# Two own-token units moved between the recurrence's channel pairs, and the memory's norm taken from one layout

## The chip, the cores and the metric

One Trainium2 chip; the program runs on 8 cores at once, each with its own 128 of the 1024 tokens. The time is that of the slowest core, in device microseconds. A core has TensorE (PE, products), VectorE (DVE), ScalarE (ACT), GpSimd (POOL) and SyncE (SP, which issues most DMAs); each works through its own queue in order, and semaphores tie them together.

## The reference, cut to what matters

```python
h = rmsnorm(x, norm_pre_mix)                       # (1024, 1024), then one projection of h, split:
lru_x, lru_y, hq, hf, hi, hg, ca, cg, gate_logits = split(h @ w_in)
# A: RG-LRU: conv(4) of lru_x, block-diagonal gates, scan over tokens, times gelu(lru_y)
a = exp(min(-8 * sigmoid(xc @ wa + ba) * softplus(-lam), -1e-6))
y_lru = scan(a, xc * sigmoid(xc @ wx + bx) * sqrt(1 - a * a)) * gelu(lru_y)
# B: HGRN2: forget gates from hf, keys 1 - f, values hi, query silu(hq), output gate silu(hg)
# C: conformer: (ca * sigmoid(cg)), depthwise conv(31), layernorm, silu
gates = sigmoid(gate_logits)                       # three of them: G0, G1, G2
mixed = (gates[0] * (y_lru @ B0) + gates[1] * (y_hgrn @ B1) + gates[2] * (y_conf @ B2)) @ w_mix_out
x = x + rmsnorm(mixed)
mem_n = rmsnorm(mem, mem_norm_g)                   # 256 memory tokens
k, v = split(mem_n @ wkv)                          # then cross-attention and a squared-ReLU MLP
```

## The kernel before

A core computes the branches for its 128 tokens from a history of 1024 (the tokens before its own, padded). Channels lie on the partitions in 8 blocks of 128. Each fp32 operand is split in a high part and a low part of TensorE's reduced fp32 form, and a product is three (high high, high low, low high).

Weights come in 220 tiles of 128 x 1024 (512 KB). `weight_order` (L66) fixes one order for all of them, and with it the order of SyncE's loads, of ScalarE's high parts (`high_to`, L1370: w_hi, a copy) and of VectorE's low parts (`low_to`, L800: w_lo, a subtraction into the place of w_raw). `place_tiles` (L118) gives each tile one of 8 slots; a load waits until PE has used the tile that had the slot, which in this part is the one eight places earlier. The lines `ahead(name)` on ScalarE and `before(name)` on VectorE say up to which tile the engine makes parts before it goes on with its own work; a tile's w_hi or w_lo thus stands at a fixed place among that engine's other instructions.

Names of the tiles: LX is lru_x (8 blocks of channels, 48 products over 1024 tokens each, `lru_inputs`, L398), CG and CA the conformer's (32 short products a block), GW the gates of a pair of blocks (48), F the forget gates of a head (48, `forget`, L415), LY lru_y, G0, G1, G2 the gate logits, B0, B1, B2 the branch projections, HQ and HG query and output gate (each a unit of 8 tiles, 6 products a tile, own tokens only), VH the values (4 tiles hold a half; a group of 24 products per block of tokens, `values`, L505, beside one tile of HQ or G2), K and MV the memory's keys and values, MIX the output projection.

The order around the change. Four pairs of blocks, b = 0 to 3: CG, CA for both blocks, LX for the next pair's first block, GW b, LX for its second; the last pair has F 0 in LX's place. In a pair VectorE makes the low parts of the conv's result (lxc_lo), the conformer's inputs (`conv_inputs`), w_lo, the evacuation of LX (`lru_out`), then lga and lgx, conv (`lru_conv`, L901), ltanh, the scan of each block, and the next block's evacuation and conv; ScalarE makes lxc_hi, w_hi, the gates lgx and lga (Sigmoid), tanh, exp, square, root. Behind the last pair: LY, F 1, G0, B0, then F 2 to F 4, VH and HQ. B0 needs y0 = h_own * gelu(LY), split in y0_hi (ScalarE) and y0_lo (VectorE), and `yg` is turned on PE for it, in the middle of G0. For each head VectorE evacuates F (`forget_evacuate`, L923), waits for two sigmoids of ScalarE, computes the gates (`forget_gates`, L933) and a scan (`forget_scan`, L944); the conformer's conv(31) is 248 short instructions (`conv_units`, L1038) laid between.

The memory, behind HG and beside G1: `mem_rows` (token layout) and `memT` (channel layout) are both loaded, 1 MB each, by ScalarE's queue; ScalarE squares mem_tok with a sum along its rows, the root is taken in two columns, spread by a diagonal and a product with ones (in G1, k = 6), and K's results are scaled with it (`memory_out`).

Of the kernel before, what the change touches and what calls it, by code (L numbers as in the profile page):

```python
# [158 lines left out]
def build(nc, xT, x_own, memT, mem_rows, wall, params, gains, carry_in, masks, ident_in, out):  # L159
    with ExitStack() as ctx:  # L160
# [53 lines left out]
        gsig0 = row("gsig0", 11, [P, D])  # L214
# [101 lines left out]
        def _(pe):  # L316
# [98 lines left out]
            def forget(h):  # L415
                if h == 0:
                    pe.wait_ge(S["lx_evac"], KB - 1)
                elif h == 1:
# [1379 lines left out]
```

## Time and profile before

| | before |
|---|---|
| median of the runs | 741.73 us (741.12 to 742.33) |
| the profiled execution | 740.3 us |
| its span, slowest core | 738.5 us (cores 732.1 to 738.5) |
| PE, DVE, ACT busy | 94%, 82%, 56% |

An engine's row in a timeline gives its start, its length, and in brackets the idle time before it with what ended that. Idle time of PE counts most here, as it is busy for nearly the whole span; a window's busy time, taken from its length, gives the idle time of a stage. PEclk is the granted share of TensorE's full clock, 2.4 GHz.

### The profile page before, as it was taken

The page shows a single profiled execution, that of the slowest core. Times are in us where ns is not written, and L with a number is a line of the kernel's source. Part 1 is how long each engine was busy: PE and PEld are TensorE (multiplying, and loading weights), DVE is VectorE, ACT ScalarE, POOL GpSimd, SP SyncE. Part 2 cuts the span into 40 slices and gives each one's busy share as a digit, 9 for nine tenths or more (in the row PEclk, how much of TensorE's full clock was granted, in tenths as well). Part 3 has the DMA queues.
Part 4 walks back from the last instruction along what each step waited for, and adds up shares of the span by engine and source line. Part 5 has one row for each costly group of instructions (what it writes and reads, how often), then busy time and mean ns, then how long its engine had stood idle before and what let it go on. Part 6 is the DMA issues. An engine that isn't in the chain of part 4 may idle for free.

```text
span 738.5 us, 8691 instructions; the slowest of 8 cores (732.1 to 738.5 us)
## 1 busy us (share of the span) xinstructions
PE 694.5 (94%) x3442; PEld 580.6 (79%) x3442; DVE 605.9 (82%) x867; ACT 413.7 (56%) x501; POOL 2.3 (0%) x6
## 2 busy tenths in 40 slices
PE   7999989999998999999999999979889999899996
PEld 6787868989876788788878889858687777778774
DVE  5989798898988899995599597869787646799986
ACT  4825856576796753223424112598555756676774
POOL 1000000000000000000000000000000000000000
PEclk9999999999999999999999999999999999999999
DMA  8740330414084911223312113799999837899970
GB/s 239 251 151 29 88 112 29 142 58 141 31 256 139 308 65 58 66 78 98 130 41 99 58 57 119 257 313 288 328 345 319 281 108 265 276 313 337 330 249 28
DMA packets 37032, 127.11 MB, mean 172 GB/s; under 512 B 3968, under 2 KB 5248, under 8 KB 36992
## 3 DMA queue, kind: packets, MB, share of 16 engines
q1 hardware_dynamic: 34096, 120.08, 49.8%
q10 hardware_dynamic: 2896, 6.48, 2.8%
q8 instruction: 27, 0.44, 0.2%
q14 instruction: 13, 0.11, 0.1%
HBM read 126.02 MB, written 0.52 MB: 171 GB/s over the span
## 4 chain that ended last, share of the span: by engine, by line
PE 57%; DVE 26%; ACT 11%; issue 4%; DMA 2%; ACTq 0%; DVEq 0%
PE ps L318 16%; PE ps L320 16%; PE ps L319 16%; DVE w_lo L779 10%; ACT w_hi L1355 3%; PE ps L539 2%; PE ps L495 2%; PE ps L344 2%; DVE lxc L906 1%; DVE f_all L947 1%; DVE conv L1046 1%; DVE zc L785 1%; DMA par<-params 1%; DVE tok L785 1%; DVE f_all L937 1%
## 5 line engine op out<-in xcount | busy, mean ns | idle before, releaser
L779 DVE TENSOR_TENSOR w_lo<-w_raw,w_hi 128x1024 fp32r<-128x1024 f32 x220 | 257.9, 1219 | 49.5 <-ACT w_hi L1355 49.3
L1355 ACT ACTIVATE w_hi<-w_raw 128x1024 fp32r<-128x1024 f32 x218 | 216.1, 1050 | 19.3 <-DMA w_raw<-wall 14.4
L318 PE MATMUL ps<-h_both,w_hi 128*128 128x512 f32 x256 | 101.4, 396 | 5.4 <-DVE w_lo L779 3.6
L320 PE MATMUL ps<-h_both,w_lo 128*128 128x512 f32 x256 | 100.5, 393 | 0.0
L319 PE MATMUL ps<-h_both,w_hi 128*128 128x512 f32 x256 | 100.3, 392 | 0.0
L318 PE MATMUL ps<-w_hi,h_both 128*128 128x512 f32 x224 | 90.3, 403 | 9.7 <-DVE w_lo L779 9.7
L320 PE MATMUL ps<-w_hi,h_both 128*128 128x512 f32 x224 | 87.7, 391 | 0.0
L319 PE MATMUL ps<-w_lo,h_both 128*128 128x512 f32 x224 | 87.7, 391 | 0.0
L318 PE MATMUL ps<-w_hi,a_hi 128*128 128x512 f32 x144 | 58.8, 408 | 6.5 <-DVE w_lo L779 2.5
L1046 DVE SCALAR_TENSOR_TENSOR conv<-u_conf,par,conv 128x128 f32<-128x128 f32 x240 | 64.2, 345 | 0.0
L318 PEld LDWEIGHTS ps<-h_both,w_hi 128*128 128x128 f32 x256 | 48.5, 189 | 16.2 <-DVE w_lo L779 2.9
L318 PEld LDWEIGHTS ps<-w_hi,h_both 128*128 128x128 f32 x224 | 42.2, 188 | 21.4 <-DVE w_lo L779 13.4
L320 PE MATMUL ps<-w_hi,a_lo 128*128 128x512 f32 x144 | 57.5, 400 | 0.0
L319 PE MATMUL ps<-w_lo,a_hi 128*128 128x512 f32 x144 | 57.4, 399 | 0.0
L320 PEld LDWEIGHTS ps<-h_both,w_lo 128*128 128x128 f32 x256 | 48.4, 189 | 10.3
L319 PEld LDWEIGHTS ps<-h_both,w_hi 128*128 128x128 f32 x256 | 48.5, 190 | 9.8
L1393 ACT ACTIVATE v_tok<-ps,small 128x512 f32<-128x512 f32 x14 | 9.6, 688 | 71.7 <-PE ps L320 71.7
L320 PEld LDWEIGHTS ps<-w_hi,h_both 128*128 128x128 f32 x224 | 42.3, 189 | 9.3
L319 PEld LDWEIGHTS ps<-w_lo,h_both 128*128 128x128 f32 x224 | 42.3, 189 | 8.0
L318 PEld LDWEIGHTS ps<-w_hi,a_hi 128*128 128x128 f32 x144 | 27.9, 193 | 15.4 <-DVE w_lo L779 4.7
L344 PE MATMUL ps<-h_both,w_hi 128*128 128x316 f32 x128 | 33.6, 348 | 0.5 <-DVE w_lo L779 0.5
L320 PEld LDWEIGHTS ps<-w_hi,a_lo 128*128 128x128 f32 x144 | 27.8, 193 | 6.2
(265 smaller groups left out, 1174.5 us busy)
## 6 DMA issues: line engine op xcount, KB each, us to landing
w_raw<-wall SPq DMA_DIRECT2D x220, 512.0 KB, 6.8
x_sb<-xT SPq DMA_DIRECT2D x3, 1024.0 KB, 15.7
x_sb<-xT SPq DMA_DIRECT2D x2, 512.0 KB, 9.0
mem_tok<-mem_rows ACTq DMA_DIRECT2D x1, 1024.0 KB, 8.4
mem<-memT ACTq DMA_DIRECT2D x1, 1024.0 KB, 7.8
gain_hgrn<-gains ACTq DMA_DIRECT2D x1, 512.0 KB, 5.0
gain_post_mix<-gains ACTq DMA_DIRECT2D x1, 512.0 KB, 8.7
x_now<-x_own ACTq DMA_DIRECT2D x1, 512.0 KB, 8.7
```

What stands on the lines that cost most here:

```text
L318: nc.tensor.matmul(to, ahi, bhi, start=start, stop=False)
L319: nc.tensor.matmul(to, ahi, blo, start=False, stop=False)
L320: return nc.tensor.matmul(to, alo, bhi, start=False, stop=stop)
L344: nc.tensor.matmul(to[:, 0:2 * CT], whi[:, w], h_both[:, :, k, T - CT:], start=k == 0, stop=False)
L495: mm = nc.tensor.matmul(bank(1)[:, h * 64:(h + 1) * 64], k_own[:, h], right, start=True, stop=True)
L539: mm = nc.tensor.matmul(bank(0)[:, cols], k_tok[:, tb, hh], v_tok[:, tb, cols], start=tb == 0, stop=tb == HB - 1)
L779: return v.tensor_tensor(to, full, hi.bitcast(F32), ALU.subtract)
L785: return v.tensor_tensor(to, a, b, ALU.mult)
L906: ins = v.scalar_tensor_tensor(lxc[:, p], lxb[p][:, j:j + T], pc(c, LRU_W + j), lxc[:, p], ALU.mult, ALU.add)
L1046: ins = v.scalar_tensor_tensor(conv[:, c], src, pc(c, CONF_W + j), conv[:, c], ALU.mult, ALU.add)
L1355: return a.activation(to, x, ACT.Copy, scale=scale)
L1393: return a.activation(to, x, func, scale=by)
```

## The change

- LY stands in pair 1, between LX 4 and GW 1, and G0 in pair 2, between LX 6 and GW 2, both in banks 2 and 3; ScalarE moves their results out (yg unchanged by gelu, gsig0 with its sigmoid) ahead of the pair's gates, and LX 5 and LX 7 wait for that. Gelu is applied later in place.
- Behind GW 3 come F 1, the turns of yg, F 2, B0 (in banks 4 and 5), F 3, F 4, with the key turns one or two steps later. VectorE's conv products and w_lo around the forget gates are laid out anew.
- `mem_rows` is no longer loaded. The squares of the channel layout (one activation of 2048 columns) are added in three steps on VectorE, summed by a product with ones behind K 2, and root and last step are taken on 256 columns; two small turns bring the columns for MV. m_diagonal and the square sums of mem_tok go.

The core of the diff ("..." where lines are left out):

```diff
+PAIR_OWN = (None, "LY", "G0")
+PAIR_LOWS = (0, 4, 4, 0)
...
-            order += [("LX", 2 * b + 2), ("GW", b), ("LX", 2 * b + 3)]
-    order += [("F", 0), ("GW", KB // 2 - 1)] + [("LY", k) for k in range(KB)] + [("F", 1)]
-    order += [(unit, k) for unit in ("G0", "B0") for k in range(KB)]
-    order += [("F", h) for h in range(2, 5)] + [("VH", q) for q in range(4)] + [("HQ", k) for k in range(KB)]
+            order += [("LX", 2 * b + 2)] + ([(PAIR_OWN[b], k) for k in range(KB)] if b else []) + [("GW", b), ("LX", 2 * b + 3)]
+    order += [("F", 0), ("GW", KB // 2 - 1), ("F", 1), ("F", 2)] + [("B0", k) for k in range(KB)]
+    order += [("F", h) for h in range(3, 5)] + [("VH", q) for q in range(4)] + [("HQ", k) for k in range(KB)]
...
 # TensorE
+                    if b:
+                        pe.wait_ge(S["lx_evac"], 2 * b + 2)
+                        own_tokens(PAIR_OWN[b], 2, 3)
...
+            forget(1)
             pe.wait_ge(S["lx_evac"], KB)
-            own_tokens("LY", 2, 3)
-            forget(1)
...
-            own_tokens("G0", 4, 5, gelu_turn)
+            pe.wait_ge(S["gelu_done"], 1)
+            turn(2, blocks_of(yg), S["yg_turned"])
+            forget(2)
             pe.wait_ge(S["y0_split"], 1)
-            tokens("B0", (bank(2), bank(3)), y0_hi, y0_lo)
+            tokens("B0", (bank(4), bank(5)), y0_hi, y0_lo)
...
-            for h in range(2, 5):
+            for h in range(3, 5):
                 forget(h)
-            values(0, "HQ", lambda tb: keys_turn(3 + tb) if tb < 2 else None)
+            keys_turn(2)
+            values(0, "HQ", lambda tb: keys_turn(3 + tb // 2) if tb in (0, 2) else None)
...
             for c in range(K_FIRST):
                 memory_keys(c)
+            pe.wait_ge(S["m_paired"], 3)
+            nc.tensor.matmul(bank(7)[:, 0:M], ones_f[:], mem_sq[:, 0], start=True, stop=True).then_inc(S["m_spread"], 1)
             pe.wait_ge(S["y2_split"], 1)
             pe.wait_ge(S["gate1_done"], 1)
...
 # VectorE
+                if PAIR_LOWS[b]:
+                    before((PAIR_OWN[b], PAIR_LOWS[b]))
                 for c in both:
                     lru_low(c)
...
             def gated_lru():
-                before(("G0", 4), 1)
...
-                before(("G0", 6), 1)
+                before(("B0", 3), 1)
                 dve.wait_ge(S["y0_hi_done"], 1)
                 low(y0_lo[:], yl[:], y0_hi[:]).then_inc(S["y0_split"], 1)
-                before(("F", 2), 1)
+                before(("F", 3), 1)
...
             gated_lru()
             forget_evacuate(1)
+            conv_units(8)
+            forget_gates(1)
             merge_first()
-            forget_gates(1)
             forget_scan(1)
             before(("F", 4), 1)
-            conv_units(8)
-            forget(2, next_low(("VH", 0)))
-            forget(3, next_low(("VH", 3)))
+            forget(2, lambda: conv_units(8))
+            before(("VH", 3), 1)
+            forget(3, lambda: conv_units(4))
             before(("HQ", 0), 1)
             forget(4, next_low(("HQ", 1)))
             for k in range(KB):
                 before(("HQ", k), 1)
-                conv_units(15)
+                conv_units(14)
...
+            before(("K", 1), 1)
+            dve.wait_ge(S["m_squared"], 1)
+            for i, w in enumerate((4, 2, 1)):
+                if i:
+                    dve.wait_ge(S["m_paired"], i)
+                add(mem_sq[:, 0:w], mem_sq[:, 0:w], mem_sq[:, w:2 * w]).then_inc(S["m_paired"], 1)
...
+            before(("B2", 2), 1)
+            dve.wait_ge(S["m_rt"], 1)
+            newton(m_r[:], m_half[:], bank(7)[:, 0:M], 1.0 / D).then_inc(S["m_read"], 1)
...
 # ScalarE
-                        ahead(("LY", 0) if b + 1 == KB // 2 else ("LX", 2 * b + 3))
+                        ahead((("LX", 3), ("LY", 6), ("G0", 6), ("GW", 3))[b])
...
-                ahead(("CA", 2 * b + 3) if b + 1 < KB // 2 else ("LY", 4))
+                ahead(("CA", 2 * b + 3) if b + 1 < KB // 2 else ("F", 1))
+                if b == 1:
+                    act.wait_ge(S["r_tok_ready"], 1)
+                    wait_tile(("LY", KB - 1))
+                    scaled(yg[:], bank(2, 2), r_own).then_inc(S["ly_moved"], 1)
+                elif b == 2:
+                    wait_tile(("G0", KB - 1))
+                    scaled(gsig0[:], bank(2, 2), r_own, ACT.Sigmoid).then_inc(S["gate0_done"], 1)
...
                 if b == 3:
-                    ahead(("G0", 1))
+                    act.wait_ge(S["ly_moved"], 1)
+                    a.activation(yg[:], yg[:], ACT.Gelu_apprx_tanh).then_inc(S["gelu_done"], 1)
+                    ahead(("B0", 2))
...
+            a.activation(mem_sq[:], mem[:], ACT.Square).then_inc(S["m_squared"], 1)
...
             ahead(("B2", 0))
+            act.wait_ge(S["m_spread"], 1)
+            rsqrt(m_r[:], m_half[:], bank(7)[:, 0:M], 1.0 / D).then_inc(S["m_rt"], 1)
             wait_tile(("G1", KB - 1))
             scaled(gsig1[:], bank(0, 2), r_own, ACT.Sigmoid).then_inc(S["gate1_done"], 1)
```

## Rows read from the trace of the kernel before

**Rows 1.** The page: span, then each engine's busy us, share and instructions.
```profile
span 738.5 us, 8691 instructions; the slowest of 8 cores (732.1 to 738.5 us)
PE 694.5 (94%) x3442; PEld 580.6 (79%) x3442; DVE 605.9 (82%) x867; ACT 413.7 (56%) x501; POOL 2.3 (0%) x6
```

**Rows 2.** Waits of PE: who for whom, us in total, times, longest.
```profile
PE ps L318 <- DVE w_lo L779: 25.2, 24, 4.1
```

**Rows 3.** Windows: stretch, length, busy (instructions) of PE, PEld, DVE, ACT, POOL, PEclk, DMA, GB/s.
```profile
86.38:202.97 116.59, 113.57 (x578) 97.67 (x577) 104.87 (x105) 75.21 (x86) 0.00 (x0) 0.99 0.29 91
202.97:253.85 50.88, 46.23 (x202) 36.34 (x201) 43.29 (x42) 38.85 (x40) 0.00 (x0) 1.00 0.74 227
481.31:535.95 54.64, 46.77 (x236) 38.73 (x235) 43.73 (x56) 42.56 (x60) 0.00 (x0) 0.97 0.96 311
...
108.60:112.30 3.70, 3.65 (x9) 2.92 (x10) 3.70 (x5) 3.01 (x4) 0.00 (x0) 0.55 0.00 0
...
253.20:291.10 37.90, 37.90 (x179) 31.55 (x178) 35.41 (x49) 17.19 (x18) 0.00 (x0) 1.00 0.29 99
...
253.20:310.40 57.20, 56.55 (x267) 46.73 (x265) 53.55 (x91) 22.95 (x26) 0.00 (x0) 1.00 0.26 87
```

**Rows 4.** PE's timeline: GW 1, F 1, G0 0, HQ 2, G1 3, K 0, B2 0.
```profile
108.65 0.55 PE L318 MATMUL ps<-lxc_hi,w_hi 128*128 128x512 f32 x1 [3.02 <-DVE w_lo L779]
...
214.84 0.39 PE L318 MATMUL ps<-h_both,w_hi 128*128 128x512 f32 x1
...
225.72 0.39 PE L318 MATMUL ps<-w_hi,h_both 128*128 128x512 f32 x1
...
310.45 0.50 PE L318 MATMUL ps<-w_hi,h_both 128*128 128x512 f32 x1 [0.70 <-DVE w_lo L779]
...
490.31 0.50 PE L318 MATMUL ps<-w_hi,h_both 128*128 128x512 f32 x1 [4.07 <-DVE w_lo L779]
...
503.08 0.39 PE L318 MATMUL ps<-mem_hi,w_hi 128*128 128x256 f32 x1 [0.83 <-DVE w_lo L779]
...
511.82 0.40 PE L318 MATMUL ps<-w_hi,y_hi 128*128 128x512 f32 x1
```

**Rows 5.** VectorE's timeline: pair 1, the last scan, thirty conv products.
```profile
99.34 3.93 DVE L906 SCALAR_TENSOR_TENSOR lxc<-lxb,par,lxc 128x1024 f32<-128x1024 f32 x3
...
103.19 2.44 DVE L779 TENSOR_TENSOR lxc_lo<-lxc,lxc_hi 128x1024 fp32r<-128x1024 f32 x2
...
107.37 2.35 DVE L779 TENSOR_TENSOR w_lo<-w_raw,w_hi 128x1024 fp32r<-128x1024 f32 x2
...
224.94 2.29 DVE L1008 TENSOR_TENSOR_SCAN lga<-ldec,lgx 128x1024 f32<-128x1024 f32 x1
...
301.29 7.96 DVE L1046 SCALAR_TENSOR_TENSOR conv<-u_conf,par,conv 128x128 f32<-128x128 f32 x30
```

**Rows 6.** ScalarE's timeline: w_hi in pair 1, last lga, roots, memory square, gate 1.
```profile
107.73 3.88 ACT L1355 ACTIVATE w_hi<-w_raw 128x1024 fp32r<-128x1024 f32 x4
...
113.29 1.12 ACT L1463 ACTIVATE lgx<-ps,par 128x1024 f32<-128x1024 f32 x1 [1.68 <-PE ps L320]
...
203.35 1.11 ACT L1463 ACTIVATE lga<-ps,par 128x1024 f32<-128x1024 f32 x1
...
216.01 2.01 ACT L1475 ACTIVATE lsq<-ltanh 128x1024 f32<-128x1024 f32 x2
...
479.55 1.05 ACT L1566 ACTIVATE mem_tok<-mem_tok 128x1024 f32<-128x1024 f32 x1
...
504.56 1.28 ACT L1393 ACT_TABLE_LOAD   x1
505.85 1.11 ACT L1393 ACTIVATE gsig<-ps,small 128x1024 f32<-128x1024 f32 x1
```

**Rows 7.** Weight loads issued from 203.0 to 215.5 us: their line, and landing times.
```profile
L1711 SPq DMA_DIRECT2D w_raw<-wall x9: 327/328/328, 203.2 to 215.0; - x9
...
DMA to landing us min/median/max: 3.6/7.5/8.0
```

More of the change, by code:

```diff
@@ L156, in wait, with build @@
         self.eng.wait_ge(self.sem, value)
-def build(nc, xT, x_own, memT, mem_rows, wall, params, gains, carry_in, masks, ident_in, out):
+def build(nc, xT, x_own, memT, wall, params, gains, carry_in, masks, ident_in, out):
     with ExitStack() as ctx:
@@ L213, in build @@
         y0_hi, y0_lo = row("y0_hi", 12, [P, KB, OWN], F32R), row("y0_lo", 10, [P, KB, OWN], F32R)
-        gsig0 = row("gsig0", 11, [P, D])
+        gsig0 = row("gsig0", 19, [P, D])
         f_own, k_own = row("f_own", 0, [P, HEADS, OWN]), row("k_own", 1, [P, HEADS, OWN])
@@ L249, in build @@
         x_gain = row("x_gain", 9, [P, D])
-        mem, mem_tok = row("mem", 0, [P, KB, M]), row("mem_tok", 12, [P, MT, D])
+        mem, mem_sq = row("mem", 12, [P, KB, M]), row("mem_sq", 6, [P, KB, M])
         mem_hi, mem_lo = row("mem_hi", 2, [P, KB, M], F32R), row("mem_lo", 0, [P, KB, M], F32R)
-        m_r, m_diagonal = row("m_r", 10, [P, M]), row("m_diagonal", 8.5, [P, M])
+        m_r, m_half = row("m_r", 10, [P, M]), row("m_half", 8.5, [P, M])
         turn_scale = row("turn_scale", 10.5, [P, OWN])
@@ L657, in tokens_by_half @@
                         mm.then_inc(S["half_done"], 1)
+            pe.wait_ge(S["m_read"], 1)
+            for t_ in range(MT):
+                mm = nc.tensor.matmul(bank(7)[:, 480 + 2 * t_:482 + 2 * t_], m_r[:, t_ * P:(t_ + 1) * P], ident[:, 0:2], start=True, stop=True)
+            mm.then_inc(S["m_turned"], 1)
             for c in range(K_FIRST, K_THEN - 1):
                 memory_keys(c)
+            pe.wait_ge(S["m_tok_ready"], 1)
+            pe.wait_ge(S["k_evac"], 3)
             turn_halves(6, macc, S["macc_done"])
@@ L964, in _ @@
                     conv_inputs(c)
-                before(("LY", 0) if last else ("LX", 2 * b + 3), 1)
+                before(("GW", b) if last else ("LX", 2 * b + 3), 1)
                 for c in both:
@@ L969, in _ @@
                 if last:
-                    before(("LY", 4), 1)
+                    before(("F", 1), 1)
                     forget_evacuate(0)
@@ L984, in _ @@
                             lru_conv(2 * b + 2)
-                        before(("LY", 5) if last else ("LX", 2 * b + 4) if b < 2 else ("F", 0), 1)
+                        before(("F", 2) if last else ("LX", 2 * b + 4) if b < 2 else ("F", 0), 1)
                 if b == 0:
@@ L996, in _ @@
                         if p == 0:
-                            before(("F", 1), 1)
+                            before(("B0", 0), 1)
                         else:
@@ L1009, in _ @@
                     if last:
-                        before(("G0", p), 1)
+                        before(("B0", p + 1), 1)
                 if not last:
@@ L1471, in _ @@
                     if b == 3 and p == 0:
-                        ahead(("F", 1))
+                        ahead(("B0", 0))
                 for p in range(2):
@@ L1514, in values_out @@
                     if tb == 0:
+                        if g == 0:
+                            forget(4)
                         keys_out(3 + 3 * g)
@@ L1525, in _ @@
             keys_out(0)
-            for h in range(2, 5):
-                ahead(("HQ", h - 2))
-                forget(h)
-                if h < 4:
-                    keys_out(h - 1)
+            forget(2)
+            ahead(("VH", 3))
+            keys_out(1)
+            forget(3)
+            keys_out(2)
             ahead(("HQ", 2))
@@ L1561, in _ @@
             a.activation(flat(o_sq), bank(4, 2), ACT.Square).then_inc(S["o_squared"], 1)
-            act.dma_start(mem[:], memT.rearrange("(k p) m -> p k m", p=P)).then_inc(S["mem_in"], 16)
             ahead(("G1", 2))
-            act.wait_ge(S["mem_tok_in"], 16)
-            for t_ in range(MT):
-                ins = a.activation(mem_tok[:, t_], mem_tok[:, t_], ACT.Square, accum_out=col("m_s", MT)[:, t_:t_ + 1])
-            done(ins)
             act.wait_ge(S["ct_mean"], 1)
```

72 lines of the change are left out of this document (28 added, 44 removed).

## The prediction

> **What bounds the kernel now.** I read the page's busy shares first [rows 1]. TensorE (PE) is busy 94% of 738.5 us, VectorE 82%: the first bound leaves 44 us of idle time, and the second is close behind it. The waits of PE [rows 2] say what the idle time is: 25.2 us of it ended with a w_lo, the low half of a weight tile. Each tile goes DMA, w_hi on ScalarE, w_lo on VectorE, then PE; so PE waits where ScalarE's or VectorE's queue has something else ahead of a tile. Then the windows [rows 3], by stage: the three pairs from 86 to 203 (3.0 us of PE idle), the stretch behind the last gates (4.7), the stage of G1, K, B2 and B1 (7.9). VectorE's own idle time in the first is 11.7 us. The single waits stand in PE's timeline [rows 4]: 3.02 ahead of GW 1, 0.70 ahead of HQ 2, 4.07 ahead of G1 3, 0.83 ahead of K 0. After the 3.02 the granted clock was 0.55 over 3.7 us [rows 3], 0.45 of it lost, some 1.6 more.
>
> PE's work does not change but for four tiny products, so the sum is made of waits: those removed and those put in. Tile prices come from [rows 4]: F is 214.84 to 225.72 = 10.9 us, 48 products, so a tile of LY, G0 or B0 (6 products) is 1.36 and a unit of eight 10.9; a head's VH group (24) is 5.4; K 0 to K 2 take 8.7.
>
> **Pair 1 (LY ahead of GW 1).** LX 4 ends at 105.6 (108.65 less 3.02). VectorE ends the conv of channel 3 at 103.2 [rows 5]; then it makes LY 0 to 3 (1.14 each, from two in 2.35), to 107.8, the two lxc_lo (2.4), conv inputs (1.8, what lies between lxc_lo's end and 107.37) and LY 4, ready at 113.1. PE ends LY 3 at 105.6 + 5.4 = 111.1 and waits 2.1. LY 4 to 7 and half of GW 1 take 10.9, to 124.0. ScalarE, in order, makes seven w_hi up to CA 5 (0.96 each, four in 3.88) [rows 6], then moves yg (1.0), then the gate lgx (1.1) that PE's second half of GW 1 needs. CA 5's slot comes free with LY 5, about 116.1; landing takes 6 to 7.5 us [rows 7], so lgx is done near 125.8: 1.8 more. New waits 3.9, old 3.0 + 1.6 + 0.3 for the start: **-1.0**. Ends: -4.9 if every wait goes, +1.6 if the clock falls as well. SyncE's queue waits for slots in order: LY 7's load stands behind LX 4's slot, GW 1's behind LY 0's (issued 107, needed as w_lo by 117.6), LX 5's behind LY 1's; landing in 4 to 8 us they are in time. LX 5 and LX 7 now wait for yg and gsig0 to leave banks 2 and 3: done 6 us and more before PE comes there, as these stand ahead of the gates on ScalarE.
>
> **Pair 2 (G0 ahead of GW 2).** There was no wait here. VectorE is in time now (pair 1 has moved PE by LY's 10.9, VectorE by 8.3). But ScalarE must make the w_hi of G0 7, GW 2, LX 7, CG 6, CA 6, CG 7, CA 7, then gsig0, then lgx. These seven slots come free every 1.36 us from LX 6's end, as in the burst of nine issues from 203.2 on, whose landings took 3.6, in the median 7.5, at most 8.0 us [rows 7]. CA 7 is issued 0.2 + 6 x 1.36 = 8.4 after LX 6 and lands at +15.9; w_hi, gsig0 and lgx make +19.0. PE has G0 (10.9) and half of GW 2 (5.4), +16.3. **+2.7**; ends 0 (each lands in 3.6) and +4.3 (with a half-speed spell).
> The Trainium skill, DMA: Bandwidth & Descriptors, section Where 436 GB/s comes from, gives a core about 358 GB/s of HBM when both cores of a pair stream: an estimate of 1.5 us for a tile of 512 KB and 10.3 for seven, where the row has 8.2 + 7.5 = 15.7 from the first issue. By that rate CA 7 would land with little delay, which is rival 3; the trace does not agree.
>
> **Behind the last gates.** Of the cover LY, F 1, G0 only F 1 stays, and F 2 joins. F 1 now follows GW 3 directly and needs the last lga, done at 204.5 [rows 6], 1.5 after GW 3's end (the windows' border at 203.0 [rows 3]); LY covered that before, and uncovered it costs the 1.5. It ends at 215.4. ScalarE's roots end at 218.0 [rows 6]; with three w_hi fewer ahead of them now (LY 6, LY 7 and F 1 become B0 0) 216.1; then gelu with its table load (1.28 + 1.11, as the gate's [rows 6]): 218.6, PE waits 3.1, turns yg (0.85), and F 2 ends at 230.4. VectorE ends the last scan (old 227.2 [rows 5]) at 225.4, 1.8 earlier as two w_hi on ScalarE are gone from its chain, then B0 2, yl (1.3), waits for y0_hi and B0 3 (both queued on ScalarE behind yl), makes B0 3 and y0_lo (y0_hi 1.0, w_hi 1.0, two passes 2.4): 232.3. PE waits 2.0; queued behind y0_lo on VectorE is all of the next part. New 6.6; old 50.9 less 32.6 for three units, 10.9 for F 1 and 0.9 for the turn: 6.5. **+0.1**.
>
> **The forget gates.** From y0_lo on PE and VectorE start together, so this does not hang on the tail. PE: B0, F 3, F 4, three key turns (0.7 each), VH 0: 10.9 + 21.8 + 2.1 + 5.4 = 40.2 until it needs HQ 0. VectorE, up to its z of head 1: four B0 and F 3 (5.7), and 1.6 for F 3's w_hi, whose slot B0 0 frees; it frees no earlier than PE starts B0. From z of head 1 to HQ 0 the old trace has 37.9 [rows 3]; less F 3's w_lo (1.1), plus 12 more conv products (3.2, from 30 in 8.0 [rows 5]), less 1.5 of waits that these fill: 38.5. Together 45.8 to 46.3: before, four VH and HQ tiles and LY, G0 lay spread ahead; now forget(2) and forget(3) are as late on VectorE while PE has F 2 behind it. PE waits 5.9. Then VectorE needs 18.8 to HQ 2 (57.2 less 37.9 [rows 3], two conv products fewer); PE has 14.5 of work (HQ 0, HQ 1, VH 1, VH 2, a key turn): 4.3. Old: 0.7 + 0.2. **+9.3**, and after a wait of 4.3 a half-speed spell, as after the 3.02, **+1.6**. From HQ 3 on VectorE spends 4.9 a tile, PE 6.8: nothing more. Ends: +4 to +12.
>
> **Memory.** ScalarE loses two squares of mem_tok (1.05 each [rows 6]), so G1 3 comes 2.2 earlier. It gains one square of 2048 columns (some 1.9, twice a 1024-wide pass) ahead of G1 6 and 7; K 0 starts 1.4 earlier, 501.7, and K 2 ends at 510.4. Then comes a new round trip: the product with ones (0.45), on ScalarE root and square over 256 columns (some 0.9), the sigmoid table (1.28 [rows 6]) and gate 1 (1.11), which before was done at 507: B2 starts at 514.2 against 511.8 [rows 4]. B2 1 to 7's w_hi queue behind that gate, and VectorE has the root's last step, k_mem and y1_lo among their w_lo: its last B2 tile is ready 11.4 after B2 0, and PE ends B2 at 527.7 against 522.7. With the turn of m_r, four small products (0.4): **+5.4**. y1_hi now waits for mem_lo, which ends (500.1) before K 0's w_hi ahead of y1_hi does: nothing. The one load left is issued where mem_tok's was, by ScalarE, and lands well before mem_hi. The 1 MB load less is worth two tiles of DMA, which runs full here (0.96 share [rows 3]); it brings the tiles earlier, but PE comes later than they do, so I give it nothing. Ends: -1 (the root hidden) to +8.
>
> **Sum.** -1.0 + 2.7 + 0.1 + 9.3 + 1.6 + 5.4 = +18.1. The profiled execution took 740.3 (its span, 738.5, and 1.8 around it): 758.4. The runs' median, 741.73, is 1.4 above it, inside the range.
>
> **The rivals.**
> 1. VectorE is not late in the forget stage (its waits there are shorter than I put them): 758.4 - 9.3 - 1.6 = 747.5. For: only 5.9 us decide. Against: all its terms are measured.
> 2. The root is hidden: gate 1 ready when K 2 ends; memory -1: 752. Against: PE itself waits for the gate behind that product.
> 3. The burst lands at 3.6 each; pair 2 is free: 755.7. Against: [rows 7].
> 4. The other side: sixteen w_lo (18.2 us) fall into VectorE's 11.7 us of waits in the pairs, and since VectorE paces PE up to HQ 2, all up to there comes up to 11.7 earlier: 740.3 - 11.7 + 5.4 = 734.0. It decides if the w_lo stand where VectorE waits. Against: they stand ahead of lxc_lo, where it does not, and its waits for lga, la and roots stay.
> 5. Half-speed spells after pair 2's, the tail's and the gate's waits too, 1.6 each and not absorbed: 763.
>
> **How the numbers follow.** Forecast 0.48, rivals 0.12, 0.08, 0.12, 0.08, 0.12. The likeliest is 758.4, its own range 753 to 764. Leaving out rival 4 and the far ends gives 746 to 765. Two per cent, about what a measurement of this kernel can tell from no change, puts the borders at 726.9 and 756.6: seven tenths of the forecast, rival 5 and little of 3 lie above, 0.49; faster 0.04, as only part of rival 4 could reach it; the rest, 0.47, within.
>
> **What would show it.** After: a PE wait near 2 ahead of LY 4, 2 to 3 in GW 2 ended by lgx, 3 ahead of the yg turns, 2 ahead of B0, near 6 at HQ 0 and 4 at HQ 2, near 3 ahead of B2 0 ended by gsig1. If HQ 0 and HQ 2 show no wait, the main term is wrong; if gsig1 is done before K 2 ends, the memory term is.

## The result, and the profile after

The changed kernel takes 762.58 us in the median of its runs, the kernel before 742.22 in the same measurement. The ratio on record is 1.0313, with a 95% interval of 1.0257 to 1.0368; the two medians by themselves give 1.0274, inside it. The kernel is slower by about 3%. In some executions the cores of one die show a lower granted clock and take some per cent longer, so the ratio is taken from the other executions, and the table of stages below leaves such cores out. The profiled execution took 758.55 us; the eleven runs of the median took 760.22 or more. The forecast, 758.4 on a profiled 740.3, is a ratio of 1.0245, just under the interval.

The page of the changed kernel, the lines that answer to [rows 1]:

```profile
span 756.8 us, 8700 instructions; the slowest of 8 cores (749.4 to 756.8 us)
...
PE 701.2 (93%) x3446; PEld 584.8 (77%) x3446; DVE 608.7 (80%) x868; ACT 414.9 (55%) x500; POOL 2.3 (0%) x6
```

The span grew by 18.3 us. PE's idle time grew from 44.0 to 55.6, by 11.6, and its busy time by 6.7, although it has only four small products more (the two turns of m_r, under 0.4 us): the rest of that is half speed. Both have to be found in the stages.

PE's timeline, slowest core (start, length, engine, line, operation, then the idle time ahead and what ended it): LY 4, the second half of GW 2, F 1, the turn of yg, B0 0, HQ 0, HQ 2, G1 3, K 0 and B2 0. F 1 and the last four answer to rows of [rows 4].

```profile
112.62 0.50 PE L321 MATMUL ps<-w_hi,h_both 128*128 128x512 f32 x1 [2.05 <-DVE w_lo L790]
...
179.50 0.50 PE L321 MATMUL ps<-lxc_hi,w_hi 128*128 128x512 f32 x1 [2.36 <-ACT lgx L1486]
...
227.48 0.50 PE L321 MATMUL ps<-h_both,w_hi 128*128 128x512 f32 x1 [1.38 <-ACT lga L1486]
...
241.61 1.06 PE L368 MATMUL ps<-ident,yg 128*128 128x128 f32 x8 [2.93 <-ACT yg L1501]
...
255.11 0.50 PE L321 MATMUL ps<-w_hi,y_hi 128*128 128x512 f32 x1
...
302.32 0.80 PE L321 MATMUL ps<-w_hi,h_both 128*128 128x512 f32 x1 [5.75 <-DVE w_lo L790]
...
321.14 0.50 PE L321 MATMUL ps<-w_hi,h_both 128*128 128x512 f32 x1 [1.58 <-DVE w_lo L790]
...
499.15 0.50 PE L321 MATMUL ps<-w_hi,h_both 128*128 128x512 f32 x1 [1.42 <-DVE w_lo L790]
...
512.73 0.58 PE L321 MATMUL ps<-mem_hi,w_hi 128*128 128x256 f32 x1 [2.09 <-DVE w_lo L790]
...
526.98 0.77 PE L321 MATMUL ps<-w_hi,y_hi 128*128 128x512 f32 x1 [3.48 <-issue]
```

The waits named ahead of the result are there: 2.05 at LY 4, 2.36 in GW 2 ended by lgx, 1.38 at F 1, 2.93 at the turn, 5.75 at HQ 0, 3.48 at B2 0. Two differ: B0 shows none, and HQ 2 shows 1.58 where 4.3 was expected. The windows say why (columns as in [rows 3]); PEclk, the granted clock, is the lower level, 1.2 GHz, in stretches of 3.4 or 6.8 us (spells, from here on) that each begin in one of the waits above or just behind it:

```profile
113.20:116.60 3.40, 3.40 (x10) 2.64 (x9) 3.40 (x4) 2.20 (x3) 0.00 (x0) 0.50 0.86 290
242.90:246.30 3.40, 3.40 (x10) 2.66 (x9) 3.37 (x5) 0.77 (x2) 0.00 (x0) 0.51 0.00 0
301.00:307.80 6.80, 5.48 (x16) 4.53 (x17) 5.79 (x7) 2.92 (x3) 0.00 (x0) 0.50 0.23 73
512.60:516.00 3.40, 3.27 (x15) 3.27 (x16) 2.71 (x4) 3.38 (x4) 0.00 (x0) 0.50 1.04 304
526.20:533.00 6.80, 6.03 (x14) 4.79 (x15) 5.08 (x7) 6.80 (x8) 0.00 (x0) 0.50 0.89 337
```

Ahead of B0, F 2 ran at half speed for 3.4 us and came as late as y0_lo did; behind HQ 0 PE spent at half speed most of what would have been the wait at HQ 2.

VectorE ahead of HQ 0 and HQ 2 shows what PE waited for there:

```profile
294.72 1.29 DVE L948 SCALAR_TENSOR_TENSOR f_all<-zc,der,f_all 128x1024 f32<-128x1024 f32 x1 [1.03 <-ACT zc L1451]
...
301.05 1.22 DVE L790 TENSOR_TENSOR w_lo<-w_raw,w_hi 128x1024 fp32r<-128x1024 f32 x1
...
312.52 7.44 DVE L1058 SCALAR_TENSOR_TENSOR conv<-u_conf,par,conv 128x128 f32<-128x128 f32 x28
319.88 1.21 DVE L790 TENSOR_TENSOR w_lo<-w_raw,w_hi 128x1024 fp32r<-128x1024 f32 x1
```

HQ 0's w_lo (301.05) stands behind all of forget 3, and HQ 2's (319.88) behind 28 conv products. ScalarE ahead of B2 0 shows the memory's round trip:

```profile
515.20 1.28 ACT L1378 ACT_TABLE_LOAD   x1
...
523.53 0.47 ACT L1378 ACTIVATE m_r<-ps,small 128x256 f32<-128x256 f32 x1 [7.04 <-PE ps L615]
...
524.47 1.28 ACT L1409 ACT_TABLE_LOAD   x1
525.76 1.11 ACT L1409 ACTIVATE gsig<-ps,small 128x1024 f32<-128x1024 f32 x1
526.77 8.63 ACT L1371 ACTIVATE w_hi<-w_raw 128x1024 fp32r<-128x1024 f32 x9
```

ScalarE stood idle for 7.04 us until PE had done the product with ones behind K 2. Only then came root, gate 1 (525.76) and nine w_hi. The profile names no releaser for PE's wait ahead of B2 0, but the gate ends at 526.87 and B2 0 starts at 526.98, so PE stood there for the gate.

In this table each stage is taken from PE's timeline of every core, as the difference of the starts of its first products: the median of the cores, and in brackets the longest. In the kernel before, the first two stages lack LY's and G0's 10.9, the fourth has them both and lacks F 2, and the fifth has F 2 (10.9 each).

| kernel | LX 4 to LX 6 | LX 6 to F 0 | of it GW 2 | F 0 to B0 | B0 to second VH group | from there to MIX |
|---|---|---|---|---|---|---|
| before | 45.7 (45.8) | 40.8 (40.8) | 10.9 (10.9) | 61.4 (61.6) | 144.0 (145.4) | 160.7 (161.2) |
| after | 55.7 (56.5) | 53.8 (54.4) | 12.9 (13.6) | 51.0 (52.2) | 143.5 (144.7) | 167.5 (167.7) |
| memory part undone | 55.7 (56.3) | 55.4 (58.5) | 14.5 (17.6) | 51.0 (52.1) | 144.6 (145.5) | 160.9 (161.4) |
| memory part alone | 45.8 (47.0) | 40.8 (40.8) | 10.9 (10.9) | 61.5 (61.5) | 145.4 (146.2) | 167.6 (168.3) |
| gate 1 first | 55.4 (57.2) | 55.8 (56.6) | 15.0 (15.7) | 51.0 (51.0) | 144.7 (147.6) | 160.6 (162.0) |
| w_lo beside sigmoids | 56.2 (57.1) | 55.0 (56.7) | 14.1 (15.8) | 51.0 (52.1) | 142.1 (144.5) | 166.4 (167.4) |
| products at HQ 0 | 55.5 (56.7) | 55.7 (58.5) | 14.9 (17.7) | 51.0 (52.1) | 145.3 (147.9) | 167.5 (167.9) |
| HQ early | 56.2 (56.9) | 56.8 (58.2) | 16.0 (17.4) | 51.0 (52.1) | 134.1 (135.9) | 166.2 (167.8) |
| pair gates early | 54.1 (55.7) | 53.9 (55.5) | 10.9 (10.9) | 55.7 (55.8) | 144.5 (146.7) | 166.1 (167.5) |
| memory alone, gate 1 first | 45.8 (47.1) | 40.8 (40.8) | 10.9 (10.9) | 61.6 (61.8) | 145.6 (146.8) | 160.6 (161.5) |
| two orders | 56.5 (56.9) | 56.3 (56.9) | 15.4 (16.1) | 51.0 (51.0) | 134.5 (135.5) | 161.3 (161.8) |
| three orders | 55.5 (59.1) | 51.7 (52.3) | 10.9 (11.4) | 51.7 (52.3) | 133.9 (135.1) | 161.4 (161.6) |

### The profile page after: what moved, and what is told of

Same layout as the page of the kernel before. It is cut to its first block, busy times and chain, and to the rows that moved or that the text cites. A ratio compares the mean times of both kernels' runs of the same rounds, so it can differ in the third digit from the quotient of the medians.

```text
span 756.8 us, 8700 instructions; the slowest of 8 cores (749.4 to 756.8 us)
## 1 busy us (share of the span) xinstructions
PE 701.2 (93%) x3446; PEld 584.8 (77%) x3446; DVE 608.7 (80%) x868; ACT 414.9 (55%) x500; POOL 2.3 (0%) x6
## 4 chain that ended last, share of the span: by engine, by line
PE 57%; DVE 24%; ACT 11%; DMA 4%; issue 3%; SPq 1%; ACTq 0%; DVEq 0%
PE ps L321 17%; PE ps L323 16%; PE ps L322 16%; DVE w_lo L790 9%; ACT w_hi L1371 3%; DMA x_sb<-xT 2%; PE ps L546 2%; PE ps L502 2%; PE ps L347 2%; DMA w_raw<-wall 2%; DVE lxc L917 1%; DVE f_all L958 1%; DVE conv L1058 1%; DVE x_sb L793 1%; DVE zc L796 1%
## 5 line engine op out<-in xcount | busy, mean ns | idle before, releaser
L321 PE MATMUL ps<-w_hi,h_both 128*128 128x512 f32 x224 | 91.0, 406 | 14.6 <-DVE w_lo L790 14.5
L323 PEld LDWEIGHTS ps<-h_both,w_lo 128*128 128x128 f32 x256 | 48.7, 190 | 10.5
L321 PEld LDWEIGHTS ps<-w_hi,a_hi 128*128 128x128 f32 x144 | 27.8, 193 | 15.4 <-DVE w_lo L790 4.7
## 6 DMA issues: line engine op xcount, KB each, us to landing
x_sb<-xT SPq DMA_DIRECT2D x3, 1024.0 KB, 16.1
```

Of the source, the lines that this page charges most:

```text
L321: nc.tensor.matmul(to, ahi, bhi, start=start, stop=False)
L323: return nc.tensor.matmul(to, alo, bhi, start=False, stop=stop)
```

## The experiments

The intervals of most ratios are some 1% wide, so where a run is to tell stages apart, the table decides.

### The memory part undone, and alone

Of the changed kernel only the memory part is taken back, and on the kernel before only the memory part is made (the cut shows the first; the second is its opposite):

```diff
-            act.dma_start(mem[:], memT.rearrange("(k p) m -> p k m", p=P)).then_inc(S["mem_in"], 16)
+            act.dma_start(mem_tok[:], mem_rows.rearrange("(t p) d -> p t d", p=P)).then_inc(S["mem_tok_in"], 16)
...
-            a.activation(mem_sq[:], mem[:], ACT.Square).then_inc(S["m_squared"], 1)
...
-            act.wait_ge(S["m_spread"], 1)
-            rsqrt(m_r[:], m_half[:], bank(7)[:, 0:M], 1.0 / D).then_inc(S["m_rt"], 1)
```

> The memory part undone (two loads, mean squares from the token layout), LY and G0 stay among the pairs. Theory (the round trip product with ones, root, gate stands between K 2 and B2): the wait of 3.5 us ahead of B2 0 and the half-speed spell behind it go, B2 starts 8.7 us after K 0 again and takes 10.9; G1 3 starts 2.2 us later. 755 to 757 us, 5 to 6 less than after. Rival (the memory part is paid by work that was late anyway): 760 to 762, no change. Rival (half-speed spells, not waits, are the loss, and they come wherever PE waited in the forget stage): 758 to 760.

> The memory part alone on the kernel before. Theory: plus 5 to 6.5 us, 747 to 748, with a wait of about 3.5 us ahead of B2 0 that gate 1 ends, and a half-speed spell in B2. Rival (the term in the sum is too high, since the load that is gone brings tiles earlier): 741 to 744. The two runs on the memory part should give the same amount with opposite sign; if they differ by over 3 us the two halves of the change are not independent.

Undone: ratio 1.0191 (1.0121 to 1.026) to the kernel before, median 758.29. Alone: 1.0089 (1.0034 to 1.0145), with 747.3 to 749.2 in its four shortest runs. From the second VH group to MIX the one has 160.9 us and the other 167.6, as the kernel before (160.7) and after (167.5) have. So the memory part costs 6.6 to 6.9 us, the same on either base. The rest, LY and G0, is independent of it.

### Gate 1 ahead of the root

```diff
             ahead(("B2", 0))
-            act.wait_ge(S["m_spread"], 1)
-            rsqrt(m_r[:], m_half[:], bank(7)[:, 0:M], 1.0 / D).then_inc(S["m_rt"], 1)
             wait_tile(("G1", KB - 1))
             scaled(gsig1[:], bank(0, 2), r_own, ACT.Sigmoid).then_inc(S["gate1_done"], 1)
             act.dma_start(x_now[:], x_own).then_inc(S["x_own_in"], 16)
+            ahead(("B2", 4))
+            act.wait_ge(S["m_spread"], 1)
+            rsqrt(m_r[:], m_half[:], bank(7)[:, 0:M], 1.0 / D).then_inc(S["m_rt"], 1)
...
-            before(("B2", 2), 1)
+            before(("B2", 4), 1)
             dve.wait_ge(S["m_rt"], 1)
```

> As after, but ScalarE makes gate 1 and the w_hi of B2 1 to 4 ahead of its wait for the product with ones, and VectorE makes B2 3 and 4 ahead of the root's last step. Theory (what costs is that gate 1, which PE waits for, queues behind the root): the wait ahead of B2 0 falls from 3.5 us to under 1, B2 takes 11 instead of 14.4, and the time falls by 6 to 8, to 753 to 755: the memory part is then free or a small gain. Rival (the root itself is the bound, it comes 2 us later behind a second table load): the wait moves to B1 0 or K 3, and the time falls by under 2.

Ratio 1.0125 (1.0039 to 1.0211). The last stage falls from 167.5 to 160.6. ScalarE's timeline of a core of this kernel:

```profile
522.84 1.12 ACT L1408 ACTIVATE gsig<-ps,small 128x1024 f32<-128x1024 f32 x1
523.86 3.89 ACT L1370 ACTIVATE w_hi<-w_raw 128x1024 fp32r<-128x1024 f32 x4
...
529.06 0.47 ACT L1377 ACTIVATE m_r<-ps,small 128x256 f32<-128x256 f32 x1
```

and PE's, where B2 0 follows the product with ones directly:

```profile
527.80 0.59 PE L615 MATMUL ps<-mem_sq,ones_f 128*128 128x256 f32 x2
528.04 0.58 PE L321 MATMUL ps<-w_hi,y_hi 128*128 128x512 f32 x1
```

The gate ends 4 us before PE needs it, the root starts 1.3 us after the product with ones does, and PE waits for neither. The loss was the order of two steps in ScalarE's queue, not the root.

### Gate 1 first, on the kernel before

The memory part alone, with the same order.

> The memory part on the kernel before, with gate 1 ahead of the root. Theory: G1 3 comes 2.2 us earlier as in all kernels with this part, B2 starts 9 to 10 after K 0, from the second VH group to MIX 160 to 161 us against 161.0 in the kernel before: 740 to 742, no change. Rival (with the 1 MB load gone and PE in time, B2 and B1 gain too): 738.

Ratio 0.9997 (0.994 to 1.0055); its three shortest runs took 738.9 to 739.4. With gate 1 first the memory part is neutral (160.6 against 160.7 us): G1 3 comes 2.6 us earlier, and three things give that back: a wait at K 0 of 2.1 us (0.8 before), a half-speed spell behind it in four cores (K 0 to B2 0 takes 10.5 us there and 9.0 in the others), and the product with ones and the turns of m_r, which now stand between K and B2 and ahead of K 3.

### The w_lo beside the sigmoids

```diff
-            forget(2, lambda: conv_units(8))
-            before(("VH", 3), 1)
-            forget(3, lambda: conv_units(4))
+            forget(2, next_low(("VH", 0)))
+            forget(3, next_low(("VH", 3)))
...
-                conv_units(14)
+                conv_units(15)
```

> As after, but in the forget stage VectorE fills the waits for the sigmoids of forget 2 and 3 with the w_lo of VH 0 and of VH 1 to 3, as the kernel before does, and not with twelve conv products, which go to later places. Theory (VectorE's queue up to HQ 0 is what PE waits for; the conv products there stand in waits of 2.1 us and cost nothing, but the four w_lo stand outside them): HQ 0's w_lo comes 3.3 us earlier, its wait falls from 5.8 to about 2.5, HQ 2's grows by 0.5, and the time falls by 2.5 to 4. Rival (what paces is PE's half speed behind the wait, 6.8 us in all cores): the spell stays, the time falls by under 1.5. Rival (the conv products are the excess): the wait falls by 3.3 all the same, but the HQ tiles give all of it back at HQ 2, and the time does not change.

Ratio 1.0217 (1.0148 to 1.0286). PE's rows for HQ 0 and HQ 2, and a window of the same core:

```profile
303.52 0.50 PE L321 MATMUL ps<-w_hi,h_both 128*128 128x512 f32 x1 [1.72 <-DVE w_lo L790]
...
322.88 0.80 PE L321 MATMUL ps<-w_hi,h_both 128*128 128x512 f32 x1 [4.65 <-DVE w_lo L790]
```

```profile
322.40:325.80 3.40, 2.92 (x7) 2.24 (x8) 3.40 (x13) 0.00 (x0) 0.00 (x0) 0.51 0.00 0
```

From B0 to HQ 0 the median core needs 43.6 instead of 47.3 us, so HQ 0's w_lo did come earlier by what the theory says. HQ 2 then starts 19.36 us after HQ 0 instead of 18.83, later by the 0.5 that the theory has as well; the wait ahead of it grew by 3.1, mostly because PE no longer spends that time at half speed behind HQ 0. But now a spell begins in or just behind the wait at HQ 2 in every core, and from HQ 2 to the second VH group it takes 78.7 to 79.5 us instead of 77.4. So the stage lost only 1.4: of the 3.7 won, 0.5 went back to VectorE's queue and some 1.6 to the clock. The last rival has it half right; not all is given back, and most of what is goes to the spell behind the wait, not to the HQ tiles. Freeing VectorE ahead of HQ 0 isn't enough while HQ 2's w_lo stands behind the conv products and PE waits there.

### Products that nobody reads, ahead of HQ 0

```diff
+                    if unit == "HQ" and tb == 0:
+                        for _ in range(40):
+                            nc.tensor.matmul(bank(7)[:, 0:P], h_hi[:, 0, 0:P], h_hi[:, 0, 0:P], start=True, stop=True)
```

> As after, with forty products of 128 columns, whose result nobody reads, ahead of HQ 0 (some 3 to 4.4 us, inside a wait of 5.8), so that PE idles there for only 1.5 to 3 us. It tells what the half-speed spell of 6.8 us behind that wait costs. Theory (VectorE sets HQ 2's start whatever PE does): the spell goes or is halved, the wait ahead of HQ 2 grows from 1.6 towards 4, HQ 2 starts 18.8 us after HQ 0 as before, and the time changes by under 1. Rival (the clock is the loss): HQ 2 starts 2 to 3 us earlier behind HQ 0, and the stage is shorter by as much.

The profiled execution took 762.97 us. PE's timeline, the forty products, HQ 0 and HQ 2:

```profile
294.50 4.58 PE L531 MATMUL ps<-h_both 128*128 128x128 f32 x40
...
300.39 0.50 PE L321 MATMUL ps<-w_hi,h_both 128*128 128x512 f32 x1 [1.31 <-DVE w_lo L793]
...
319.22 0.79 PE L321 MATMUL ps<-w_hi,h_both 128*128 128x512 f32 x1 [4.14 <-DVE w_lo L793]
```

Windows of this kernel, from HQ 0 to HQ 2 and behind HQ 2, and below them of the changed kernel, from HQ 0 to HQ 2:

```profile
300.40:319.20 18.80, 14.67 (x67) 11.89 (x67) 17.63 (x41) 6.08 (x7) 0.00 (x0) 1.00 0.17 56
319.10:322.50 3.40, 3.28 (x9) 2.60 (x10) 3.40 (x15) 0.00 (x0) 0.00 (x0) 0.51 0.02 5
```

```profile
302.30:321.10 18.80, 17.24 (x67) 13.92 (x67) 17.64 (x41) 6.06 (x7) 0.00 (x0) 0.85 0.18 57
```

At full clock and at 0.85 HQ 2 starts 18.8 us after HQ 0, and so it does in all eight cores of both kernels: VectorE's queue sets it, and the half speed behind HQ 0 costs nothing, because it only fills the next wait. In five cores the spell there is gone; the wait at HQ 2 is 4.1, what the prediction had put there (4.3), and a spell comes behind that wait, where nothing covers it: from HQ 2 to the second VH group these cores take 78.8 to 79.8 us. In the other three a spell of 3.4 us still stands between HQ 0 and HQ 2, the wait is 2.5, no spell follows it, and they take 77.4, as the changed kernel does. The stage is no shorter (145.3 against 143.5), and the time was expected to change by under 1 us, where this execution is 4.4 above the changed kernel's: 1.8 of it in this stage and 1.9 in pair 2 (LX 6 to F 0), by the medians. The rival that the clock is the loss falls for the way from HQ 0 to HQ 2.

### HQ 0 to HQ 2 early

Besides the w_lo beside the sigmoids, ScalarE makes HQ 0 and 1 with VH 1 to 3, VectorE makes each HQ tile a round earlier, and on PE one key turn moves from behind HQ 0 to behind HQ 1:

```diff
-            forget(2, lambda: conv_units(8))
-            before(("VH", 3), 1)
-            forget(3, lambda: conv_units(4))
-            before(("HQ", 0), 1)
-            forget(4, next_low(("HQ", 1)))
+            forget(2, next_low(("VH", 0)))
+            forget(3, next_low(("HQ", 0)))
+            forget(4, next_low(("HQ", 2)))
             for k in range(KB):
-                before(("HQ", k), 1)
+                before(("HQ", min(k + 1, KB - 1)), 1)
...
-            ahead(("VH", 3))
+            ahead(("HQ", 1))
...
-            values(0, "HQ", lambda tb: keys_turn(3 + tb // 2) if tb in (0, 2) else None)
+            values(0, "HQ", lambda tb: keys_turn(2 + tb) if tb in (1, 2) else None)
```

> As with the w_lo in the sigmoids' waits, and besides HQ 0 to 2 are made as early as their w_hi allow: HQ 0 with VH 1 to 3 beside the sigmoid of forget 3, HQ 1 and 2 beside that of forget 4, each later HQ one round ahead of its conv products; the key turn 3 moves behind HQ 1. Theory (the order of VectorE's queue is the fault, as HQ 0 stands behind 8 us of forget 3 and HQ 2 behind 28 conv products of 7.5 us, and not its amount of work): waits at HQ 0 and HQ 2 under 1 us each, from B0 to the second VH group 133 to 136 us instead of 143.5 (the kernel before: 134 without F 2), no spell near 300, the time 8 to 10 less: 751 to 753. Rival (VectorE's amount of work bounds the stage): waits move to the key turns and to HQ 3 to 7, and the time falls by under 3.

Ratio 1.0106 (1.0037 to 1.0175); the shortest runs took 751.3 and 753.1. HQ 0 and HQ 2 show no wait:

```profile
304.06 0.39 PE L321 MATMUL ps<-w_hi,h_both 128*128 128x512 f32 x1
...
318.48 0.39 PE L321 MATMUL ps<-w_hi,h_both 128*128 128x512 f32 x1
```

VectorE's rows show VH 1 to 3 with HQ 0, then HQ 1 and 2, and the conv products behind them:

```profile
294.93 4.62 DVE L790 TENSOR_TENSOR w_lo<-w_raw,w_hi 128x1024 fp32r<-128x1024 f32 x4
...
307.65 2.35 DVE L790 TENSOR_TENSOR w_lo<-w_raw,w_hi 128x1024 fp32r<-128x1024 f32 x2
...
316.24 4.02 DVE L1058 SCALAR_TENSOR_TENSOR conv<-u_conf,par,conv 128x128 f32<-128x128 f32 x15
```

From B0 to the second VH group it takes 134.1 us, 9.4 less than after and 1.0 more than the kernel before without F 2. VectorE has the same work, so its order was at fault. That the moved key turn alone does nothing was not tried.

### The gates of the pairs early

```diff
-                ahead(("CA", 2 * b + 3) if b + 1 < KB // 2 else ("F", 1))
+                ahead(("CA", 3) if b == 0 else ("LX", 2 * b + 3) if b + 1 < KB // 2 else ("F", 1))
...
-                    before(("CA", 2 * b + 3), 1)
+                    before(("LX" if b else "CA", 2 * b + 3), 1)
```

> As after, but in pairs 1 and 2 ScalarE makes the w_hi of CG 4 to CA 5 and of CG 6 to CA 7 behind the move of yg or gsig0 and the first gates, not ahead of them (only LX 5 and LX 7 stay ahead), and VectorE waits for them later too. Theory (PE's wait in GW 2, 1.2 to 6.7 us over 10.9 of work in the cores seen so far, is the gate lgx queued behind the last landing of a burst): GW 2 takes 10.9 to 12 in every core, the spell near 180 is gone, pair 2 costs nothing and the time falls by 3 to 5, to 756 to 758. Rival (VectorE then makes these w_lo too late, with the conv of pair 3 ahead of them): a new wait at CG 6 or F 0 and no gain. Rival (the slowest core is slow for another reason): the mean core gains 3, the time under 1.

Ratio 1.0315 (1.0263 to 1.0367): no gain. GW 2 does take 10.9 us in every core, so the gate behind the landings was what PE waited for. But VectorE's queue took its place, at G0 4 and at GW 3, in PE's timeline:

```profile
167.31 0.55 PE L321 MATMUL ps<-w_hi,h_both 128*128 128x512 f32 x1 [1.84 <-DVE w_lo L790]
...
218.32 0.50 PE L321 MATMUL ps<-lxc_hi,w_hi 128*128 128x512 f32 x1 [2.82 <-DVE w_lo L790]
```

F 0 to B0 takes 4.7 us more. The first rival holds: four w_lo moved behind the first gate of each pair are four w_lo ahead of the next block's conv.

### Two orders, and a third

The first joins gate 1 first with HQ early. The second adds a smaller move in pair 2 alone: only CG 7 and CA 7 go behind the gates, and their w_lo stand ahead of channel 6's conv.

```diff
-                ahead(("CA", 2 * b + 3) if b + 1 < KB // 2 else ("F", 1))
+                ahead(("CA", 2 * b + 3) if b < 2 else ("CA", 6) if b == 2 else ("F", 1))
...
-                    before(("CA", 2 * b + 3), 1)
+                    before(("CA", 6 if b == 2 else 2 * b + 3), 1)
...
+                            if b == 2:
+                                before(("CA", 7), 1)
                             s.wait(gated[0])
```

> After, with both orders that paid alone: gate 1 ahead of the root, and the early w_lo of HQ 0 to 2. Theory (the two losses lie in different stages and add): from B0 to the second VH group 134 us, from there to MIX 161 us as in the kernel before, the sum 9 + 6 = 15 below after: 745 to 747, still above the kernel before by what pair 2 costs (2 to 6 us in the slowest core). Rival (losses are not additive, as PE comes earlier into the memory part and waits there for landings): 750.

> The same, and in pair 2 ScalarE makes the w_hi of CG 7 and CA 7 behind the first gates (LX 7, CG 6 and CA 6 stay ahead of gsig0), while VectorE makes their w_lo ahead of the conv of channel 6. Theory (pair 2 has two bounds close together: the gate behind the last landing of the burst, and VectorE's queue up to GW 3): GW 2 takes 10.9 to 12 in every core, GW 3 waits up to 1.5 for its w_lo, the slowest core gains 1 to 4: 742 to 745. Rival (VectorE gives all of it back at GW 3, as when four tiles were moved): 745 to 747, no change.

Two orders: median 745.22, ratio 1.003 (1.0011 to 1.005). The two gains add: 134.5 and 161.3 us in the two stages. Three orders: median 741.21, ratio 0.9954 (0.9928 to 0.998), the only kernel of the study whose interval lies below 1, by half a per cent. The two differ in pair 2 alone: by 4.0 us in the medians, 4.4 in the profiled executions (744.87 and 740.48) and 0.0076 in the ratios, which is 5.6 us. That is the upper end of the 1 to 4 that were expected, or above it. LX 6 to F 0 falls from 56.3 to 51.7, which is the 40.8 of before and G0's 10.9, and F 0 to B0 gives 0.7 back.

## Why the prediction was right or wrong

Most of the mechanisms were found again, and the sum fits the execution that was traced; for the kernel it came out too low, as its other runs took longer. **The step that failed is the price of the clock**: the sum has one new half-speed spell, 1.6 behind the wait at HQ 2, and none behind the waits in pair 2 and at K 0. In the traced execution none came behind HQ 2; one stood at K 0 in five of eight cores and cost 1.5, and one in GW 2, which costs about as much, came in most cores of five kernels that share this stage. Point by point, stage by stage, for the median core:

- **Pair 1**, forecast -1.0: 55.7 less 10.9 is 44.8, against 45.7, so -0.9. The wait at LY 4 is 2.05 (2.1). The 1.8 in GW 1 came in no core (0.3 at most). The number holds by luck: five cores had a half-speed spell in LY that the sum lacks and took 55.6 to 56.5, the three without it 54.1 to 54.7.
- **Pair 2**, forecast +2.7: in the traced execution it is +2.1 in the median core and +2.7 in the longest (54.4 less 10.9 and 40.8). In the five other traced kernels with this stage unchanged in all cores (memory part undone, w_lo beside, products at HQ 0, HQ early, two orders) the median core lost 3.3 to 5.1 and the longest 5.0 to 6.8. The landing ("CA 7 is issued 0.2 + 6 x 1.36 = 8.4 after LX 6 and lands at +15.9") was sized rightly: over these 40 cores CA 7 landed 7.5 us after its issue in the median (5.7 to 9.6; the forecast took 7.5 [rows 7]), and PE waited 2.5 in the median. What the sum leaves out, and has only in the far end of its bounds (+4.3), is the half-speed spell behind that wait. It came in 26 of the 40 cores, and GW 2 took there 3.8 to 6.8 us more than its 10.9, in the other 14 cores 1.0 to 2.8. In the traced execution of the changed kernel it came in none of the eight, so that this execution hit the forecast is in part luck. PE's row for the second half of GW 2 and a window behind it, from a core of two orders:

```profile
181.44 0.79 PE L321 MATMUL ps<-lxc_hi,w_hi 128*128 128x512 f32 x1 [3.40 <-ACT lgx L1483]
```

```profile
181.30:184.70 3.40, 3.26 (x8) 2.59 (x9) 2.71 (x4) 2.04 (x3) 0.00 (x0) 0.50 0.02 5
```

Three orders, which takes this wait and its spell away, gives 4.0 to 5.6 us. That pair 2 also made the other runs of the changed kernel longer than the traced one is likely, but they have no trace, so it is not shown.
- **Behind the last gates**, forecast +0.1: 51.0 against 61.4 less 10.9, so +0.5. F 1's 1.38 and the turn's 2.93 were forecast (1.5 and 3.1); the 2.0 at B0 was in the slowest core spent at half speed in F 2.
- **The forget gates**, forecast +9.3 and 1.6 for the clock: 143.5 against 144.0 less 10.9, so +10.4. HQ 0's 5.75 stood as 5.9, and the 18.8 from HQ 0 to HQ 2 as 18.8. The 1.6 did not come as forecast: the spell stood behind HQ 0, where it cost nothing, and none followed HQ 2. The cause was named rightly (VectorE's queue up to HQ 0 and HQ 2), and HQ early shows that it was its order: with the order changed nearly all of it goes. Rival 1 falls.
- **The conv products** there were priced at 3.2 less 1.5 of waits. In the trace of after they stand wholly in the waits for the sigmoids: even behind the four of forget 3 VectorE idled 1.03 us more (the row at 294.72 above). They were no loss, but they took the place of w_lo that could have stood there.
- **Memory**, forecast +5.4: +6.8. In cores 3, 6 and 7 of the traced execution, where PE ran K 0 to K 2 at full speed, B2 0 came 12.8 after K 0's start (forecast 12.5), and the stage took 166.0, which is +5.3. In the other five K 0 ran at half speed (the window from 512.6), B2 0 came 14.2 to 14.3 after it, and the stage took 167.4 to 167.7. So what the sum lacks here is that spell, some 1.5. PE's rows for K 0 and B2 0 in core 3:

```profile
509.39 0.39 PE L321 MATMUL ps<-mem_hi,w_hi 128*128 128x256 f32 x1 [2.09 <-DVE w_lo L790]
...
522.19 0.47 PE L321 MATMUL ps<-w_hi,y_hi 128*128 128x512 f32 x1 [3.48 <-issue]
```

The spell at 526.2 cost little: B2 took 13.8 us behind it, 13.5 in cores with half of that spell, and the forecast had 13.5, set by VectorE's queue. Rival 2 falls: PE did wait for the gate. That reordering two steps on ScalarE would make the part free was not foreseen.
- **The clock**: the prediction charged one new spell, 1.6, and took one away. The five windows above are 23.8 us at half speed, where the kernel before has 6.8 in the same stages (from 109.0 and from 491.2), and PE's busy time rose by 6.7. So rival 5 came true in part, in pair 2 though not in the trace of the changed kernel; behind the turn of yg and behind the gate, where it has spells too, they came and were covered. The waits shrank by what PE spent at half speed: idle time rose by 11.6, not by the 18 or so of waits in the sum.
- **Rival 4**, the other side, falls: the sixteen w_lo did not fall into VectorE's waits. Rival 3, that the burst lands early, falls with 2.36 us of wait in GW 2.

The medians add to -0.9 + 2.1 + 0.5 + 10.4 + 6.8 = 18.9. The slowest core of the one trace against that of the other gives -0.9 + 2.7 + 0.5 + 9.8 + 6.7 and -0.5 ahead of LX 4, 18.3; the profiled execution rose by 18.25.

The estimate from the Trainium skill, DMA: Bandwidth & Descriptors, section Where 436 GB/s comes from, 10.3 us for seven tiles, does not agree with the trace: from G0 7's issue to CA 7's landing it was 15.5 us in the slowest core of the changed kernel, 8.2 to CA 7's issue and 7.3 from there.

## What to carry to other kernels

A unit of PE work that has no dependence is cover for the engine that is late beside it; before it is moved, the question is which engine paces the place that it leaves, and here VectorE did. Where a change leaves an engine the same work and the next stage waits for one item of it, look at what stands ahead of that item in its queue: three changes of order took this kernel from a ratio of 1.0313 to 0.9954 without removing a product or a w_lo. The price of a wait is the wait and the half-speed spell that may follow it, unless a later wait covers that; and a landing that decides a wait should be taken from all cores at its late end, since the slowest core is the time.

## What the runs showed of the hardware

**One burst lands differently in two cores of one execution.** In the kernel with the memory part undone, CA 7 landed 9.4 us after its issue on core 1 and 6.5 on core 2, and the gate that stands behind it on ScalarE moved with it. ScalarE's rows of core 1 (CA 7's w_hi, lgx) and PE's row for the second half of GW 2:

```profile
179.56 1.06 ACT L1365 ACTIVATE w_hi<-w_raw 128x1024 fp32r<-128x1024 f32 x1 [1.51 <-DMA w_raw<-wall]
...
181.52 1.10 ACT L1480 ACTIVATE lgx<-ps,par 128x1024 f32<-128x1024 f32 x1
```

```profile
182.68 0.80 PE L321 MATMUL ps<-lxc_hi,w_hi 128*128 128x512 f32 x1 [4.40 <-ACT lgx L1480]
```

and the same three of core 2:

```profile
174.68 1.06 ACT L1365 ACTIVATE w_hi<-w_raw 128x1024 fp32r<-128x1024 f32 x1 [0.42 <-DMA w_raw<-wall]
...
176.64 1.10 ACT L1480 ACTIVATE lgx<-ps,par 128x1024 f32<-128x1024 f32 x1
```

```profile
177.80 0.50 PE L321 MATMUL ps<-lxc_hi,w_hi 128*128 128x512 f32 x1 [1.55 <-ACT lgx L1480]
```

The one wait is 4.40 us, with a half-speed spell (the row's 0.80 us against 0.50), the other 1.55 without one. Why one core's burst lands later was not tried.

**A half-speed spell follows some waits and not others of the same length.** In the changed kernel all eight cores waited 2.03 to 2.05 us at LY 4. In cores 0, 3 and 5 the next tile took 1.5 us (1.36 at full speed), and in the other five 1.8 to 2.7; core 1's window from 113.2 is one of these. In GW 2 a spell came in 26 of 40 cores, behind or in waits of 1.9 to 4.6 us, and none in the 14 others, whose waits were 0.7 to 2.5. A prediction can give such a spell a chance, and the eight cores make it likely that one of them has it.

**A spell costs only what no later wait covers.** Behind HQ 0 6.8 us at half speed cost nothing, since VectorE set the next start 18.8 us later in either case, and in B2 they cost 0.3 at most. Behind HQ 2 (in the kernel with the forty products: 78.8 to 79.0 us to the second VH group with a spell of 3.4, 77.4 without one) and at K 0 (14.3 us to B2 0 with it, 12.8 without) some 1.5 was paid.
